# Spreading the cumulated decays with bf16 products of an exact three-part split, in place of f32 products

### What is the reference?

```python
def ssd_recurrence(x, dt, A, Bh, Ch, h0):
    la = dt * A                                     # (B, L, 8 heads)
    def step(h, inp):                               # one chunk
        xc, dtc, lac, bc, cc = inp
        cum = jnp.cumsum(lac, axis=1)
        decay = jnp.exp(jnp.where(mask, cum[:, :, None] - cum[:, None, :], -jnp.inf))
        scores = jnp.einsum('bihn,bjhn->bijh', cc, bc) * decay
        xdt = xc * dtc[..., None]
        y = jnp.einsum('bijh,bjhp->bihp', scores, xdt) + jnp.einsum(
            'bihn,bhpn->bihp', cc * jnp.exp(cum)[..., None], h)
        ...
```

### What does the change do?

The f32 product that spreads the sums of one head over the partitions is replaced by one bf16 product. The sums come out of one more f32 product with the heads on the partitions, three times (rows 0, 64 and 96 on). DVE splits them into three bf16 parts (`split3`): the rounded value, the rounded rest, and the rest of that. A constant 0/1 matrix (`selc`) then picks the three rows of a head and adds them in f32 on each of the 128 partitions (`spread`). The order of the work moves: the odd chunk's sums are made between the projections of k and q, and both splits stand in DVE's list ahead of the evacuations of k and of q. A scratch tile for squares is dropped (the squares go to og and yg, with a wait each), and the staging tile becomes part of another.

```diff
             def cumulate(c):
-                la_ = latok[:, c % 2, :]
                 b = take("cum", c)
                 e.wait_ge(*la.at(c // 2))
-                mm(b[:, 0:8], tri_f[:, :], la_, True, True).then_inc(*cum.up(c))
+                mm(b[:, 128:256], larep[:, c % 2, :], tri_f[:, :], True, True).then_inc(*cumT.up(c))
+                mm(b[:, 0:8], tri_f[:, :], larep[:, c % 2, 0:8], True, True).then_inc(*cum.up(c))
+
+            def spread(c):
+                if c == 0:
+                    e.wait_ge(*k_sel.at(2))
                 for g in range(2):
                     b = v4(take("bcu%d" % g, c)[:, :], 4)
+                    e.wait_ge(*cs3.at(c, "lo"))
                     for hh in range(4):
-                        i = mm(b[:, hh, :], la_[:, 4 * g + hh:4 * g + hh + 1].broadcast_to([128, 128]), tri_f[:, :], True, True)
+                        i = mm(b[:, hh, :], selc[:, 4 * g + hh:4 * g + hh + 1].broadcast_to([128, 128]), cumS[:, :], True, True)
                     i.then_inc(*bcu.up(c, g))
...
                     cumulate(2 * p)
                     for i in range(4):
+                        if i == 2:
+                            spread(2 * p)
+                            cumulate(2 * p + 1)
                         b = take("kq", p, i)
                         proj(b[:, 0:SC], p, (C_K, C_Q)[i // 2] + (i % 2) * 128, 128).then_inc(*kqm.up(p, i))
                 if 2 <= p:
                     out_proj(p - 2, 1)
                 if p < NSC:
-                    cumulate(2 * p + 1)
+                    spread(2 * p + 1)
...
+            def split3(c):
+                b = bank_of[("cum", c)][:, 128:256]
+                e.wait_ge(*cum.at(c))
+                if c:
+                    e.wait_ge(*bcu.at(c - 1, 1))
+                e.tensor_copy(out=cumS[:, :], in_=b).then_inc(*cs3.up(c, "hi"))
+                e.wait_ge(*cs3.at(c, "hi"))
+                tt(cumr[64:128, :], b[64:128, :], cumS[64:128, :], ALU.subtract).then_inc(*cs3.up(c, "r"))
+                e.wait_ge(*cs3.at(c, "r"))
+                e.tensor_copy(out=cumS[64:128, :], in_=cumr[64:128, :]).then_inc(*cs3.up(c, "mid"))
+                e.wait_ge(*cs3.at(c, "mid"))
+                tt(cumS[96:128, :], cumr[96:128, :], cumS[96:128, :], ALU.subtract).then_inc(*cs3.up(c, "lo"))
...
-                    tt(latok[:, :, :], dtt[:, :, :], A_rep[:, :].unsqueeze(1).broadcast_to([128, 2, 8]), ALU.mult).then_inc(*la.up(p))
+                    for ci in range(2):
+                        tt(larep[:, ci, 0:8], dtt[:, ci, :], A_rep[:, :], ALU.mult)
+                        i = tt(larep[:, ci, 64:128].rearrange("p (a b) -> p a b", a=2)[:, :, 0:8], dtt[:, ci, :].unsqueeze(1).broadcast_to([128, 2, 8]),
+                               A_rep[:, :].unsqueeze(1).broadcast_to([128, 2, 8]), ALU.mult)
+                    i.then_inc(*la.up(p))
...
                 if p < NSC:
+                    split3(2 * p)
                     differences(2 * p)
                     e.wait_ge(*enbe.at(p))
                     for cc in range(2):
                         e.wait_ge(*kqm.at(p, cc))
                         tt(ktT[:, cc, :], bank_of[("kq", p, cc)][:, 0:SC], enb[:, cc, :], ALU.mult).then_inc(*kqd.up(p, cc))
+                    split3(2 * p + 1)
                     for cc in range(2):
                         e.wait_ge(*kqm.at(p, 2 + cc))
```

More of the change, by code:

```diff
@@ L92, in ring_orders @@
         if p < NSC:
-            c_ += [("cum", 2 * p), ("bcu0", 2 * p), ("bcu1", 2 * p)]
+            c_ += [("cum", 2 * p), ("bcu0", 2 * p), ("bcu1", 2 * p), ("cum", 2 * p + 1)]
             f += [("kq", p, i) for i in range(4)]
@@ L97, in ring_orders @@
         if p < NSC:
-            c_ += [("cum", 2 * p + 1), ("bcu0", 2 * p + 1), ("bcu1", 2 * p + 1)]
+            c_ += [("bcu0", 2 * p + 1), ("bcu1", 2 * p + 1)]
         for i in range(8):
@@ L171, in build_program @@
         negh = sb("negh", [128, 1], F32)
-        stg = sb("stg", [48, 128], F32)
         prm = sb("prm", [128, 48], F32)
@@ L206, in build_program @@
         dtt = sb("dtt", [128, 2, 8], F32)
-        latok = sb("latok", [128, 2, 8], F32)
         kpad = sb("kpad", [128, 4, 128], BF16)
@@ L224, in build_program @@
         yg = sb("yg", [128, 512], BF16)
-        sqj = sb("sqj", [128, 512], BF16)
+        larep = sb("larep", [128, 2, 128], F32)
+        cumS = sb("cumS", [128, 128], BF16)
+        cumr = sb("cumr", [128, 128], F32)
+        selc = sb("selc", [128, 8], BF16)
         ogT = sb("ogT", [128, 2, 4, SC], BF16)
@@ L233, in build_program @@
         smp = sb("smp", [128, 676], F32)
+        stg = smp[0:48, 0:128]
         smpb = sb("smpb", [128, 320], BF16)
@@ L239, in build_program @@
         k_pool = sig("k_pool", keys=[(n,) for n in ("ones_f", "negh", "tri_f", "ident_f", "mask_bf", "ident_bf")])
-        k_zero = sig("k_zero", keys=[(n,) for n in ("S_f", "S_bf", "hT_f", "hpad", "xbc", "qpad", "C0", "C1", "kpad", "Bpad")])
+        k_zero = sig("k_zero", keys=[(n,) for n in ("S_f", "S_bf", "hT_f", "hpad", "xbc", "qpad", "C0", "C1", "kpad", "larep", "selc", "Bpad")])
         k_stg = sig("k_stg", keys=[(0,)], step=96)
@@ L244, in build_program @@
         k_prmT = sig("k_prmT", keys=[(0,)])
+        k_sel = sig("k_sel", range(3))
         k_prm = sig("k_prm", keys=[(n,) for n in ("prm", "nba2", "A")])
@@ L271, in build_program @@
         kqm = sig("kqm", SS, range(4)); kqd = sig("kqd", SS, range(4))
-        cum = sig("cum", CC); ccd = sig("ccd", CC)
+        cum = sig("cum", CC); cumT = sig("cumT", CC); cs3 = sig("cs3", keys=[(c, n) for c in CC for n in ("hi", "r", "mid", "lo")]); ccd = sig("ccd", CC)
         bcu = sig("bcu", CC, two); dif = sig("dif", CC, two); dec = sig("dec", CC, two); ecu = sig("ecu", CC, two)
@@ L1026, in y_phase @@
                             e.wait_ge(*orst.at(c - 1, "mean"))
+                            e.wait_ge(*ogt.at(c - 1))
                         for h in range(4):
-                            ins = act(sqj[:, h * 128:(h + 1) * 128], b[:, h * 128:(h + 1) * 128], AF.Square, accum_out=ss[:, 8 + h:9 + h])
+                            ins = act(og[:, h * 128:(h + 1) * 128], b[:, h * 128:(h + 1) * 128], AF.Square, accum_out=ss[:, 8 + h:9 + h])
                         ins.then_inc(*osq.up(c))
@@ L1050, in y_phase @@
                             e.wait_ge(*yrst.at(c - 1, "mean"))
+                            e.wait_ge(*ygt.at(c - 1))
                         for g in range(2):
-                            ins = act(sqj[:, g * 256:(g + 1) * 256], yx[:, g * 256:(g + 1) * 256], AF.Square, accum_out=ss[:, 12 + g:13 + g])
+                            ins = act(yg[:, g * 256:(g + 1) * 256], yx[:, g * 256:(g + 1) * 256], AF.Square, accum_out=ss[:, 12 + g:13 + g])
                         ins.then_inc(*ysq.up(c))
@@ L1418, in vector_program @@
             for n, t in (("S_f", S_f), ("S_bf", S_bf), ("hT_f", hT_f), ("hpad", hpad), ("xbc", xbc_raw), ("qpad", qpad),
-                         ("C0", Cpad[0]), ("C1", Cpad[1]), ("kpad", kpad), ("Bpad", Bpad)):
+                         ("C0", Cpad[0]), ("C1", Cpad[1]), ("kpad", kpad), ("larep", larep), ("selc", selc), ("Bpad", Bpad)):
                 e.memset(t[:], 0.0).then_inc(*k_zero.up(n))
+            e.wait_ge(*k_pool.at("ident_f"))
+            e.wait_ge(*k_zero.at("selc"))
+            for j, r0 in enumerate((0, 64, 96)):
+                pr = slice(r0, r0 + 32)
+                e.tensor_copy(out=selc[pr, :], in_=ident_f[pr, r0:r0 + 8]).then_inc(*k_sel.up(j))
             e.wait_ge(*k_prmT.at(0))
```

### Where does the old version spend its time?

The page is one execution under the profiler, slowest core; times in us unless marked ns, Lnnn a source line. Parts: engine busy times, 40 slices in busy tenths (PEclk is TensorE's granted clock), DMA queues, the critical chain, the costliest instruction groups (busy, mean ns, idle before and its releaser), DMA issues.

```text
span 693.3 us, 14261 instructions; the slowest of 8 cores (688.9 to 693.3 us)
## 1 busy us (share of the span) xinstructions
PE 551.1 (79%) x4329; PEld 396.8 (57%) x4375; DVE 447.8 (65%) x997; ACT 356.4 (51%) x861; POOL 161.6 (23%) x244
## 2 busy tenths in 40 slices
PE   2548593797779794997969995989599889898993
PEld 1346261675546673665746773767367666665571
DVE  4436355668747885777747894698577956755324
ACT  3567345564466355564566556555646654533221
POOL 4201200522300331022200441035202420231222
PEclk9959795799969996998979997999799989999999
DMA  9999995211012201130012211231111200102301
GB/s 172 148 184 158 167 162 92 57 37 41 22 62 90 79 31 34 51 147 17 24 61 95 77 31 46 92 102 38 46 48 78 78 16 1 62 4 78 122 1 64
DMA packets 30505, 50.49 MB, mean 73 GB/s; under 512 B 5946, under 2 KB 17821, under 8 KB 30432
## 3 DMA queue, kind: packets, MB, share of 16 engines
q0 software_dynamic: 15664, 14.21, 15.9%
q1 hardware_dynamic: 14768, 35.38, 15.5%
HBM read 50.63 MB, written 13.26 MB: 92 GB/s over the span
## 4 chain that ended last, share of the span: by engine, by line
PE 51%; issue 13%; DVE 13%; DMA 10%; ACT 8%; POOL 4%; DVEq 1%; ACTq 0%; POOLq 0%
PE pb L454 47%; DMA w_in_bf<-w_in 10%; DVE yx L1091 3%; DVE og L1099 2%; DVE caccs L1099 2%; ACT xn L793 2%; PE pt L477 1%; ACT caccs L793 1%; DVE yx L1096 1%; ACT sqj L793 1%; POOL mrgT L1528 1%; ACT L793 1%; DVE smp L1099 1%; DVE ebn L1099 1%; DVE tg L1099 1%
## 5 line engine op out<-in xcount | busy, mean ns | idle before, releaser
L454 PE MATMUL pb<-xnT,w_in_bf 128*128 128x256 bf16 (+1 forms) x1728 | 218.1, 280 | 23.7 <-DVE ygT L1099 8.1
L454 PEld LDWEIGHTS pb<-xnT,w_in_bf 128*128 128x128 bf16 (+1 forms) x1728 | 170.3, 100 | 60.3 <-issue 30.2
L454 PE MATMUL pb<-w_in_bf,xnT 128*128 128x512 bf16 (+1 forms) x480 | 89.2, 324 | 11.8 <-ACT tg L793 9.5
L1528 POOL TENSOR_TENSOR mrgT<-tg 128x256 bf16<-128x256 f32 x64 | 51.0, 797 | 144.3 <-DVE tg L1099 138.5
L1099 DVE SCALAR_TENSOR_TENSOR caccs<-xbc_raw,prm,caccs 128x256 f32<-128x256 f32 x144 | 62.7, 491 | 23.6 <-ACT caccs L793 23.5
L793 ACT ACTIVATE tg<-pb 128x512 f32<-128x512 f32 x64 | 38.1, 595 | 63.0 <-PE pb L454 46.1
L454 PE MATMUL pb<-wout,mrgT 128*128 128x512 bf16 x242 | 65.8, 434 | 4.4 <-issue 2.1
L454 PEld LDWEIGHTS pb<-w_in_bf,xnT 128*128 128x128 bf16 x512 | 40.4, 99 | 47.9 <-issue 13.9
L1099 DVE SCALAR_TENSOR_TENSOR tg<-tg,pb 128x512 f32<-128x512 f32 x64 | 43.8, 684 | 32.5 <-PE pb L454 28.6
L1091 DVE TENSOR_TENSOR xnT<-pt,prm 128x1024 bf16<-128x1024 bf16 x16 | 19.6, 1223 | 50.2 <-PE pt L477 50.1
L454 PEld LDWEIGHTS pb<-wout,mrgT 128*128 128x128 bf16 x256 | 27.3, 109 | 41.0 <-issue 21.3
(11 more groups left out here) (219 smaller groups left out, 1007.1 us busy)
## 6 DMA issues: line engine op xcount, KB each, us to landing
xb<-xp SPq DMA_DIRECT2D x32, 512.0 KB, 4.2
yp<-xb SPq DMA_DIRECT2D x16, 512.0 KB, 2.9
w_in_bf<-w_in POOLq DMA_DIRECT2D x7, 1024.0 KB, 41.8
wout<-w_out POOLq DMA_DIRECT2D x2, 1024.0 KB, 38.6
w_in_bf<-w_in POOLq DMA_DIRECT2D x2, 768.0 KB, 15.4
ebn<-sgla SPq DMA_DIRECT2D x5, 256.0 KB
glas<-ebn SPq DMA_DIRECT2D x5, 256.0 KB
ebn<-sssm SPq DMA_DIRECT2D x5, 256.0 KB
```

The source lines that it names most:

```text
L454: return e.matmul(out, lhsT=lhsT, rhs=rhs, start=start, stop=stop)
L1528: e.tensor_tensor(out=mrgT[:, i, :], in0=tg[:, 0, :], in1=tg[:, 1, :], op=ALU.add).then_inc(*mrg.up(p - 1, i))
```

### What were the times without the change?

| what | value |
|---|---|
| time, median of 3 runs | 695.19 us (694.92 to 695.5) |
| profiled execution: time, span of its slowest core | 695.18 us, 693.3 us |
| TensorE matmul (PE) busy | 551.1 us, 79% |
| TensorE weight load (PEld) busy | 396.8 us, 57% |
| VectorE (DVE) busy | 447.8 us, 65% |
| ScalarE (ACT) busy | 356.4 us, 51% |
| GpSimd (POOL) busy | 161.6 us, 23% |
| chain that ended last | PE 51%, issue 13%, DVE 13%, DMA 10%, ACT 8% |
| spread products, f32 (`pb<-tri_f,latok`) | x256, 35.6 us busy |

### What did the forecast say?

The prediction took almost always busy TensorE, then DVE's odd differences, to bound each superchunk's first part. Odd differences 0.4 to 0.8 us later, passed on in seven superchunks, add 3 to 6 us: 699.5 us, range 688 to 707.

### What happened to the run time?

Change in run time: +1.8%.

The changed kernel took 708.15 us (median of 4 runs, 707.08 to 709.39) against 695.35 us for the kernel before: ratio 1.0176, 95% interval 1.0145 to 1.0207. It is 1.8% slower, about 12.5 us (12.8 between the medians, 12.3 between the means, which the ratio compares); the forecast was 699.5 us with a range up to 707. A few executions of a program run in a slower state, at a lower granted clock on one die; times and ratios here leave them out.

The account below looks back on a forecast made before the run.

Parts of the forecast that it names:

- the relay that the forecast named: First part of each superchunk: TensorE needs DVE's split after only half of the four k and q projections' 3.66 us.
- the length of this path: Even differences over 1 us later, then ktT, qpad and output projection; odd differences 0.4 to 0.8 us later per superchunk.
- The stall for the split: TensorE waiting for DVE's split between the k and q projections, some 0.3 us.
- The split's length: Four small dependent DVE steps per chunk, estimated 1.2 to 1.5 us, or 2.4 to 3.0 us a superchunk.
- TensorE's saving: Cheaper spread products: about 1.3 us less a chunk, 21 us over eight superchunks if TensorE alone set the end.
- The second superchunk: Has no output projection to hide the splits, so it should lose a little more than the others.
- DVE's idle time: DVE's free time in each superchunk's first part, about 2.2 us, against 2.4 to 3.0 us of added split.

### Why the direction was right and the size wrong

The forecast said slower by about 4 us because of a relay between TensorE and DVE; the time rose by about 12.5 us. Point by point:

- **The main cause** is the relay that the forecast named. In the new order the even chunk's spread stands between the projections of k and of q, and it waits for DVE's split. DVE's differences wait for the spread, and in DVE's list the evacuations of k (ktT) and of q (qpad) stand behind the differences and the splits. TensorE needs the PSUM banks that they empty. In the middle superchunks PE stood still 0.78 us at the spread and 1.20 us ahead of the last projection of q, which takes the bank that ktT empties. The second half of the output projection, which takes the bank of the first half of qpad, began 0.22 us after that was done. The stretch from the first product of the even chunk's sums to DVE's small step just ahead of the odd chunk's differences grew from 9.89 to 11.48 us, and by 13.1 us over eight superchunks, against some 12.5 us in time. The kernel before with this order alone, f32 products and no split, took 1.0153 times its time, and evacuating k ahead of the differences there brought it back to 0.9998.
- **The step that failed: the length of this path.** The forecast let the even differences start over 1 us later, ktT and qpad by that and by the second split, the output projection wait for their banks, and so the odd differences come 0.4 to 0.8 us later. The path is there, and its size was too small. The even differences started 1.78 us later (3.60 against 1.82 us behind the even sums), the first half of qpad was done 2.8 us later (8.63 against 5.81 us), and the stretch grew by 1.59 us. Seven superchunks at 0.4 to 0.8 us made 3 to 6 us; measured were 13.1 us in all eight.
- **The wait that was overlooked.** The ring has three banks and the projections are four, so the last projection of q already waits for a bank, ahead of the output projection. This is the 1.20 us above. In the kernel before with the new order alone this wait was 0.84 us and, as the 0.9998 shows, the whole cost. In the changed kernel it runs beside the other: the second half of the output projection began as its own bank came free, so without the wait for ktT alone it would hardly have begun earlier (an estimate from these times). How the missing 1 us a superchunk divides between the two is not shown.
- **The stall for the split** was put at some 0.3 us; it was 0.78.
- **The split's length** was right: estimated 1.2 to 1.5 us, measured 1.40 (291.18 to 292.58 us). That most of it lies on the path was seen too little: with three of its four steps left out the kernel took 1.0070 times the time before in place of 1.0176.
- **TensorE's saving** was put at 1.3 us a chunk, 21 us in all, and is smaller. From start to next start the eight f32 products took 1.86 us (292.29 to 294.15), where the forecast took their 2.03 us of busy time, and the bf16 ones 0.46 us (292.73 to 293.19); the extra sum took about 0.28. That leaves 1.1 us a chunk, 18 us in all, and PE as a whole was busy 13.5 us less. On the path it was worth little. From the end of the output projection to the first odd difference passed 1.22 us before (292.31 to 293.53) and 1.12 us after (300.38 to 301.50), since DVE's residual and ccol fill that time anyway: the odd chunk's faster spread gave 0.10 us. The even chunk's was more than spent on the waits.
- **The second superchunk** did lose more, as forecast: 2.6 us in the stretch (8.59 to 11.18).
- **The sum, from the stretches,** one step after the other: the new order with f32 products +1.05 us (10.94 less 9.89), the cheap products with one rounding step in that order -0.44 (10.50 less 10.94), the three further steps of the splits +0.98 (11.48 less 10.50): together 1.59 us a superchunk.
- **DVE's idle time,** put at 2.2 us against 2.4 to 3.0 us of new work, was a real second limit. With all four projections ahead of the spread and k and q evacuated ahead of the differences, PE waits 0.21 to 0.37 us for the bank, and the kernel still took 707.59 us: DVE's list is full, and PE waits 0.71 to 1.06 us for the odd split. With only the first rounding step of the split in that order it took 697.79 us. So neither a better place nor the load alone explains the result; taking away one limit uncovers the other.
- **Left open:** that last kernel, with a stretch 0.79 us shorter than the kernel before, was not faster in all (1.0016). Behind the stretch of the second superchunk, which has no output projection to hide the odd split, it lost 3.2 us on core 0, and in the part behind the last superchunk's sums another 3.2 us at a granted clock of 0.94 against 0.98. Why the clock was lower there is not known.

### What carries over to other kernels?

Before work is moved in an in-order list, write down for each product the bank it takes and who empties it: a ring of three banks under four products makes the fourth depend on another engine's list, and whatever is put ahead of the evacuations in that list delays it. Cheaper products on the busiest engine are worth only what the next consumer can use; ask what else fills the same interval (here a residual and a small evacuation). Where a saving on one engine is paid by dependent steps on another, price the steps on the path, start to start, and then count whether that engine's list still fits the interval.

### What did the runs show of the hardware?

The subtraction over 32 partitions took 0.29 us and the one over 64 partitions 0.29 us, so the narrower one was not shorter (it reads SBUF alone, the other PSUM too). The rounding over 128 partitions, from PSUM, took 0.28 us and the one over 64, from SBUF, 0.22 us; which of the two differences counts there is not shown. From start to start each dependent step cost 0.33 to 0.39 us. The Trainium skill, "VectorE: DVE Perf Modes", section "Rules for kernel authors", advises to keep the number of chained operations small; the run without three of them, 0.98 us a superchunk shorter, agrees.

An f32 product of 128 columns shows as two instructions and cost 0.23 us from start to start (8 products in 1.86 us), a bf16 one 0.058 us (8 in 0.46 us), 4.0 times less. The Trainium skill, "FP8 and Floating Point Precision", section "TensorE Precision Notes", gives a true FP32 product four passes; the trace agrees.

With the split in the old order, TensorE waited 2.39 us in one superchunk and 2.54 us in the next before the same projections of k and q. Windows over the projections (us from and to, length, busy time and instructions by engine, granted clock, DMA share, GB/s):

```profile
297.60:302.90 5.30, 5.30 (x35) 4.08 (x34) 3.66 (x12) 3.37 (x6) 0.21 (x2) 0.68 0.01 2
...
378.90:382.70 3.80, 3.75 (x37) 3.19 (x36) 3.66 (x12) 2.41 (x5) 0.00 (x0) 1.00 0.02 4
```

The granted clock was 0.68 on average behind the first wait, so mostly at its lower level of 1.2 GHz, and 1.00 (2.4 GHz) behind the second: the same 32 products took 5.32 us in one superchunk and 3.71 us in the other. So a wait of this length was followed by a lower clock in one case and not in the other. In the changed kernel, with waits of 0.78 and 1.20 us, the clock of the superchunk shown stayed at 1.00.
